# First norms before the lower bound, w_in's u columns as a transfer of their own, and row stores between the w_up loads

### Which function is being tuned?

```python
def trunk_layer(x, ...):                       # x is 2048 x 1024 per core (and 128 x 1024 sample rows)
    h = rmsnorm(x, ln1_g)
    proj = h @ w_in                            # 1024 x 2560, columns: u 256, q 512, fp 512, i 512, g 512, qx 256
    u, q, fp, i, g, qx = jnp.split(proj, SPLITS, axis=-1)
    o_pool, new_pool = pool_mixer(u, ...)      # trailing-window means
    o_hgrn, new_S = hgrn2_mixer(q, fp, i, g, S0, lb, onorm_g)   # gated recurrence, lb: lower bound of the gate
    o_x = cross_attn(qx, mem_k, mem_v)         # mem_k, mem_v = rmsnorm(memory) @ w_mem_kv
    x = x + jnp.concatenate([o_pool, o_hgrn, o_x], -1) @ w_out
    h = rmsnorm(x, ln2_g)
    a, b = jnp.split(h @ w_up, 2, axis=-1)     # 1024 x 5632
    x = x + (gelu(causal_conv3(a)) * b) @ w_down
```

### What does the change do?

ScalarE does the norms of tile 0 first, and then the tanh for lb; VectorE does tile 0's four norm products first, and then lb's arithmetic and the constants. w_in's first piece (columns 0 to 768) becomes two, 0 to 256 and 256 to 768. SyncE waits for the second of them before it issues sconv, memory's rows and all that follows. Near tile 3's end, w_up loads 0 and 1 are issued first, then the four row stores with loads 2 and 3 after stores 1 and 2, then loads 4 to 7. One semaphore (y_ln) is merged into another (y_rs).

```diff
         def pe_in_tile(t):
             pe.wait_ge(hT_set('n1', t, 3))
+            pe.wait_ge(d_wu(0))
+            for j in (0, 1):
+                pe_in(t, j)
             pe.wait_ge(d_win[0](0))
-            for j in (0, 1, 2, 3, 4, 5):
+            for j in (2, 3, 4, 5):
                 pe_in(t, j)
...
         def act_program():
-            act.wait_ge(lb_step(0))
-            act.e.activation(out=lbc[:, 8:12], in_=lbc[:, 8:12], func=AF.Tanh, scale=0.5).then_inc(lb_tanh.tick(0), 1)
             act_sq('n1', 0, 0)
...
             act_scale('n1', 0, 3)
+            act.wait_ge(lb_step(0))
+            act.e.activation(out=lbc[:, 8:12], in_=lbc[:, 8:12], func=AF.Tanh, scale=0.5).then_inc(lb_tanh.tick(0), 1)
...
             dve.e.tensor_sub(out=lbc[:, 8:12], in0=prm[:, 88:92], in1=prm[:, 92:96]).then_inc(lb_step.tick(0), 1)
+            for s in range(4):
+                dve_norm('n1', 0, s)
             dve.wait_ge(lb_tanh(0))
...
-            for s in range(4):
-                dve_norm('n1', 0, s)
             for t in range(4):
                 dve_tile(t)
...
             pool.wait_ge(d_x0[0](0))
-            for i, (a, b) in enumerate(((0, 768), (768, 1280), (1280, 1792), (1792, 2560))):
+            pool.e.dma_start(out=win[:, :, 0:256], in_=cols(w_in, 0, 256)).then_inc(d_wu.tick(0), 16)
+            for i, (a, b) in enumerate(((256, 768), (768, 1280), (1280, 1792), (1792, 2560))):
                 pool.e.dma_start(out=win[:, :, a:b], in_=cols(w_in, a, b)).then_inc(d_win[i].tick(0), 16)
...
+            sp.wait_ge(d_win[0](0))
             sp.e.dma_start(out=cst_tok[:], in_=sconv[:, :]).then_inc(d_sc.tick(0), 16)
             for s in range(2):
                 sp.e.dma_start(out=xmem[s][:], in_=mem[s * 128:(s + 1) * 128, :]).then_inc(d_mem.tick(s), 16)
...
             sp.wait_ge(v_mm(4, 0))
-            for r in range(5):
+            for r in range(2):
                 sp_up(r)
+            for s in range(4):
+                sp_x1(3, s)
+                if s in (1, 2):
+                    sp_up(s + 1)
+            sp_up(4)
             sp.wait_ge(mixh_set(3, 3)); sp.wait_ge(o_mm(3, 3)); sp.wait_ge(z_mm(3, 3))
             for r in range(5, 8):
                 sp_up(r)
-            sp_x1(3, 0)
-            sp_x1(3, 1)
-            sp_x1(3, 2)
-            sp_x1(3, 3)
```

More of the change, by code:

```diff
@@ L240, in program @@
         ah_T, ah_set = sig('ah_T'), sig('ah_set')
-        d_win = [sig('d_win%d' % i, 16) for i in range(4)]
+        d_wu = sig('d_wu', 16); d_win = [sig('d_win%d' % i, 16) for i in range(4)]
         d_wkv, d_wout = sig('d_wkv', 16), sig('d_wout', 16)
@@ L274, in program @@
         co_T, co_set, d_co = sig('co_T'), sig('co_set'), [sig('d_co%d' % i, 16) for i in range(2)]
-        dn_mm, xd_set, y_sq, y_ln, y_rs, y_set = sig('dn_mm'), sig('xd_set'), sig('y_sq'), sig('y_ln'), sig('y_rs'), sig('y_set')
+        dn_mm, xd_set, y_sq, y_rs, y_set = sig('dn_mm'), sig('xd_set'), sig('y_sq'), sig('y_rs'), sig('y_set')
         d_sp, d_ohs, d_ops = sig('d_sp', 16), [sig('d_ohs%d' % i, 16) for i in range(4)], sig('d_ops', 16)
@@ L1050, in act_y @@
             act.wait_ge(y_sq(t, s)); act.wait_ge(consts_set(0))
-            act.e.activation(out=stat[:, 40 + n % 4:41 + n % 4], in_=stat[:, 16 + n % 4:17 + n % 4], func=AF.Ln, bias=epsc).then_inc(y_ln.tick(t, s), 1)
-            act.wait_ge(y_ln(t, s))
+            act.e.activation(out=stat[:, 40 + n % 4:41 + n % 4], in_=stat[:, 16 + n % 4:17 + n % 4], func=AF.Ln, bias=epsc).then_inc(y_rs.tick(t, s, 'ln'), 1)
+            act.wait_ge(y_rs(t, s, 'ln'))
             if n >= 4:
```

### What does the profiler show before the change?

One profiled execution on the slowest core, in us unless ns is written; L12 is line 12 of the kernel. 1 busy time (PEld: TensorE's weight loads), 2 busy tenths in 40 slices (PEclk: granted clock), 3 DMA queues, 4 the chain that ended last, 5 costly groups with the idle time before them and its releaser, 6 DMA issues.

```text
span 989.7 us, 14382 instructions; the slowest of 8 cores (980.3 to 989.7 us)
## 1 busy us (share of the span) xinstructions
PE 820.6 (83%) x4728; PEld 405.4 (41%) x4812; DVE 538.7 (54%) x1009; ACT 464.8 (47%) x747; POOL 64.5 (7%) x91
## 2 busy tenths in 40 slices
PE   1777498698696878597468799999999999998996
PEld 1344244343342453253123344444444444444662
DVE  2353655755745654444685236674466725666453
ACT  5287467557638652264115334544246423331351
POOL 2014021010000020011240000000000000000000
PEclk9998699899988998798789899999999999999998
DMA  9949999999999989822757323010421013000012
GB/s 235 165 62 182 157 126 151 145 190 135 164 172 129 156 234 337 280 58 69 221 156 232 141 107 107 5 40 1 146 68 43 1 43 128 1 1 2 1 61 104
DMA packets 72024, 117.66 MB, mean 119 GB/s; under 512 B 3895, under 2 KB 49606, under 8 KB 70512
## 3 DMA queue, kind: packets, MB, share of 16 engines
q0 software_dynamic: 43104, 38.31, 30.5%
q1 hardware_dynamic: 28848, 78.43, 25.2%
HBM read 123.19 MB, written 44.95 MB: 170 GB/s over the span
## 4 chain that ended last, share of the span: by engine, by line
PE 59%; DMA 16%; ACT 9%; DVE 8%; issue 6%; SPq 1%; DVEq 0%; ACTq 0%; POOL 0%; POOLq 0%
PE ps L702 16%; PE ps L665 14%; PE ps L669 13%; PE ps L332 6%; DMA x_d<-sb_xr 5%; PE ps L470 3%; DMA sb_xn<-x_d 3%; PE ps L682 2%; DMA sb_win<-w_in 2%; DMA o_hgrn_s<-sb_S0f 1%; DMA sb_xn<-x_tok 1%; DMA sb_xr<-x_tok 1%; DVE sb_mixT L1231 1%; DVE sb_A L1181 1%; ACT sb_hb L760 1%
## 5 line engine op out<-in xcount | busy, mean ns | idle before, releaser
L669 PE MATMUL ps<-sb_hT,sb_wup 128*128 128x512 bf16 x691 | 168.4, 384 | 11.9 <-DVE sb_mT L1396 11.1
L665 PE MATMUL ps<-sb_hT,sb_wup 128*128 128x512 bf16 x682 | 170.8, 391 | 3.9 <-DVE sb_hT L1107 1.7
L1018 ACT ACTIVATE sb_cbuf<-ps,sb_prm 128x512 f32<-128x512 f32 x88 | 68.2, 776 | 194.9 <-PE ps L665 97.5
L702 PE MATMUL ps<-sb_wdn,sb_mT 128*128 128x512 bf16 x685 | 154.5, 383 | 1.4 <-issue 0.2
L332 PE MATMUL ps<-sb_hT,sb_win 128*128 128x512 bf16 x500 | 121.6, 404 | 20.4 <-DVE sb_hT L1107 10.7
L669 PEld LDWEIGHTS ps<-sb_hT,sb_wup 128*128 128x128 bf16 x704 | 69.5, 99 | 97.9 <-issue 18.3
L665 PEld LDWEIGHTS ps<-sb_hT,sb_wup 128*128 128x128 bf16 x704 | 69.2, 100 | 86.1 <-issue 10.9
L702 PEld LDWEIGHTS ps<-sb_wdn,sb_mT 128*128 128x128 bf16 x704 | 68.8, 99 | 81.5 <-issue 3.9
L332 PEld LDWEIGHTS ps<-sb_hT,sb_win 128*128 128x128 bf16 x512 | 52.3, 103 | 85.6 <-issue 32.6
L1410 DVE SCALAR_TENSOR_TENSOR sb_cbuf<-ps,sb_prm,sb_cbuf 128x510 f32<-128x510 f32 x88 | 65.9, 749 | 9.2
L1455 DVE TENSOR_TENSOR sb_xd<-ps,sb_xd 128x512 f32<-128x512 f32 x34 | 23.5, 691 | 85.6 <-PE ps L702 82.7
(11 more groups left out here) (239 smaller groups left out, 989.1 us busy)
## 6 DMA issues: line engine op xcount, KB each, us to landing
up_d<-w_up POOLq DMA_DIRECT2D x22, 512.0 KB, 67.8
sb_wup<-up_d SPq DMA_DIRECT2D x11, 1024.0 KB, 17.9
sb_xd<-x_d SPq DMA_DIRECT2D x17, 512.0 KB, 3.5
y_tok<-sb_xd SPq DMA_DIRECT2D x17, 512.0 KB, 2.6
sb_xn<-x_tok SPq DMA_DIRECT2D x16, 512.0 KB, 10.8
sb_xr<-x_tok SPq DMA_DIRECT2D x16, 512.0 KB, 12.7
x_d<-sb_xr SPq DMA_DIRECT2D x16, 512.0 KB, 12.8
sb_xm<-x_d SPq DMA_DIRECT2D x12, 512.0 KB, 3.9
```

The source lines that it names most:

```text
L665: ins = pe.e.matmul(pa[:, :], lhsT=wup[:, r, kk, o:o + 128], rhs=hT[:, kk, :], start=(kk == 0), stop=(kk == 7))
L669: ins = pe.e.matmul(pb[:, :], lhsT=wup[:, r, kk, 256 + o:256 + o + 128], rhs=hT[:, kk, :], start=(kk == 0), stop=(kk == 7))
L702: ins = pe.e.matmul(p[:, :], lhsT=m, rhs=wdn[:, kk, c * 512:(c + 1) * 512], start=(kk == 0), stop=(kk == 21))
L1018: act.e.activation(out=cbuf[j % 3][:], in_=banks.of('a', t, j)[:, :], func=AF.Identity, scale=cw(2, j), bias=cb(j)).then_inc(c_id.tick(t, ...
```

### How fast was the old version?

| what | value |
|---|---|
| time, median of 3 runs | 994.63 us (994.36 to 996.06) |
| the profiled execution: its time, its span | 990.69 us, 989.7 us |
| TensorE matmul busy | 820.6 us (83%) |
| VectorE, ScalarE busy | 538.7 us (54%), 464.8 us (47%) |
| TensorE busy in 0 to 25 us, 25 to 50 us | 4.49 us, 19.29 us |
| TensorE busy in 370 to 390, 390 to 410 us | 15.51 us, 9.15 us; granted clock 0.83, 0.77 |
| TensorE's idle time before L669 (w_up, b half), whole span | 11.9 us, of it 11.1 for DVE's L1396 |
| w_in pieces, issue to landing, median of two each | 29.0 us (768 columns), 27.2 us (512 columns) |
| first w_in piece, by the chain of waits | 11.58 to 30.47 us |
| DMA share in the first 15 of 40 slices | 0.9 or more in all but one |
| chain that ended last | PE 59%, DMA 16%, ACT 9%, DVE 8% |

### What was predicted before the run?

The prediction took the kernel as bound by TensorE (83% busy). It summed 994.6 - 4 (start) - 10.5 (gate) = 980 us, taken as 981, range 974 to 990.

### Faster or slower?

The edit saved 0.72% of the run time.

The kernel takes 987.92 us (median of 8 runs) against 994.52 us before (median of 8): ratio 0.9928, 95% interval 0.990 to 0.9956, 0.7% faster. Compared once more, it took 0.990 of the kernel before (0.9872 to 0.9927).

The account below looks back on a forecast made before the run.

Parts of the forecast that it names:

- This place: FFN's first gate product (L1396): row stores of s = 1 and 2 land by 391 us, before the gate wants them at 393.
- w_up load 2: Near tile 3's end: issued near 381 us under the change, wanted only near 404.
- The gate's term: First FFN gate product: 10.8 us stop plus 1.7 us slow matmuls returned, less 2 us; 10.5 us in the sum.
- sample work: Deduction at the FFN gate: 2 us taken off for sample work that waits on its own transfers (sb_Vs).
- The start's term: Tile 0's first input matmul: TensorE starts near 24 us, some 6 us earlier, of which 4 us is kept.
- the last w_in piece: Tile 0's input weights: last piece lands near 54 us, wanted at 56.9, so not all of the lead stays.
- later row loads: After the start: DMA is full up to 370 us, so these loads eat part of TensorE's lead.
- The way to the other side: w_up pieces 2 to 4, up to 20 us later, stall matmuls; start's lead lost; about 998 us; slower: chance 0.05.

### Why the time came out inside the range, and above its likeliest value

**The main cause of the gain.** The FFN's first gate product overwrites buffers whose row stores must have landed. Those stores were queued behind eight w_up loads of 1 MB and landed some 24 us after issue (median of three on core 6). With the stores put between the loads and nothing else changed, they land in 4.9 us, TensorE's wait for the gate falls from 9.7 to 0.3 us (mean of eight cores), and the kernel takes 0.9924 of its time before. Behind five loads they land in 17.3 us, and 2.2 us of the wait are left. With all eight loads left in front and only the start changed, the gate still stands 9.9 us. This place was foretold rightly, and so was that w_up load 2, now issued later, would stall nothing: no wait for sb_wup shows.

**The gate's term was too large.** I put 10.5 us: 10.79 of stop and 1.7 of slow matmuls on one core, less 2 for sample work. The stretch from the first w_up to the first w_down matmul became 7.5 us shorter with the stores alone, 6.3 and 6.4 with the whole change. Two things are in the difference. The core that the rows came from had one of the longer stops, 10.8 to 11.1 us, where the mean of eight is 9.7. And the giving back was 3.2 us, not 2, and at another place than I named: at the key loads (sb_kst), which waited 0 before, and not at the value loads (sb_Vs), whose 4.0 us became 3.7. The Trainium skill, "DMA: Bandwidth & Descriptors", section "Queues, rings and completion order", says that a DMA engine works through one ring in order and takes turns between rings. The trace agrees with both halves: on one core, stores in SyncE's queue behind its loads took 24.4 us, and key loads in GpSimd's queue got through beside w_up loads, but in 7.3 instead of 3.0 us.

**The start's term was right in size, 4 us, and wrong in its steps.** That the size came out is in part luck. I forecast TensorE's first input matmul near 24 us, with the norms 1.5 us earlier; it came at 22.2, a lead of 9.4 us, and the normalised rows were ready 2.4 us earlier (mean of eight cores). I kept 4 us of the lead, and the start alone is worth 4.3 us (ratio 0.9957). I gave two reasons for what would be lost: the last w_in piece, landing near 54 us as before and wanted at 56.9, and later row loads in full queues. The row loads took nothing to speak of: with the start alone the lead was already down to 1.0 us at tile 0's value matmuls, and from tile 1 (3.6 us) to the sample's input (3.2 us) it held. It was eaten by w_in's own later pieces, and not by the last alone. The step that failed is the one by which the last w_in piece would land near 54 us as before, while memory's rows leave w_in's way. They only move into the way of its later pieces: the last one landed at 60.3 us instead of 54.5 (mean of eight cores), and at 57.0 us with memory's rows issued at once, and the waits for w_in added up to 9.3 us where they had been 8.7. What kept some 4 us of the lead was ScalarE, a term that my sum did not have: its chain of table work in tile 0 needs only the columns up to fp and began 5.7 us sooner (one core), so that it ran while TensorE waited for w_in. Before, TensorE stood 4.7 us in tile 0 for what that chain delivers; with the start's part alone, 0.0 us. This is read from the waits in the traces; no kernel was run that changes it by itself. With memory's rows issued at once again, and the rest of the start's change kept, the first matmul came 3.0 us later, the values 3.2 us earlier, and the ratio was 0.9959, the same. So what the start brings does not hang on the deferral; it comes with the norms first and the split of the u columns, which were not run apart.

**The sum.** Forecast 981 us, measured 987.9. Alone, the start gave what I put down, and the stores 3 us (by the stretch of 7.5 us) less than the 10.5 of the gate's term; in the whole change the stretch gave 4 us less. That makes some 983 to 985 us. In the first profile the first w_up matmul came 2.2 us later than before in spite of the lead, after a wait for the last ln2 rows of 11.8 us against 6.9. Part of the rest is scatter: the single runs reach from 981.2 to 995.3 us, that wait was 9.7 us when the same kernel was profiled again, and its ratio was then 0.990, which on 994.5 us would be 984.6 us. The other part may be that the two places do not add up. By the mean span of the eight cores over several executions the start alone gives 4.4 us, the stores alone 7.7, and both together 10.0, so some 2 us are lost between them (three executions of the whole change, on another chip than the parts). Why is open.

**The way to the other side,** w_up pieces stalling the matmuls for longer than the gate did, did not come about. Something milder did, with another tile: key loads issued while w_up loads were under way took 7.3 us instead of 3.0. With loads 0 to 4 issued as early as before and the stores behind them, TensorE's wait for keys was still 2.9 us, so it does not come from loads 2 to 4 being late; whether it comes from loads 5 to 7, or from TensorE asking for its keys sooner, was not told apart.

### What carries over to other kernels?

A transfer whose landing frees a buffer should not be queued behind bulk loads that nobody needs yet; look for the wait that names a store, and count the bytes issued ahead of it in the same queue. Before moving a transfer "out of the way" of a casting load, look when the last piece that the stage needs lands: the moved bytes come back beside a later piece. A lead at the first matmul is not worth its size: here 9.2 us there were 1.0 us three pieces of weights later, and 3.6 us at the next tile, because a wait for another engine had gone. So read the lead stage by stage, with the waits that end each stage, and on all cores, before adding it to a sum.

### What did the runs show of the hardware that was not expected?

The DMA share says little about how much more fits in. In 12 to 20 us it was 1.07 at 268 GB/s with w_in's cast load and memory's rows together, and 0.90 at 103 GB/s with nearly the cast load alone (core 6; mean of eight 1.04 at 273 and 0.76 at 84). Even with the cast counted twice, by the float32 that it reads (an estimate, 206 GB/s), that is less. Plain loads with 4 KB rows made the cast load's first piece slower (11.8 instead of 6.3 us) and its last one no later (57.0 against 58.6 us).

Eight cores running the same program on data of the same shape issued the same row load (the last ln2 rows) between 350.8 and 369.8 us over the kernels here, and within one execution up to 14.8 us apart. The load then took 12.2 to 15.1 us, on the mean of eight cores, in the seven profiles. That spread is made in the first 360 us, where the DMA queues are full; the stage from w_down on is the same within 1.1 us on the means of all seven profiles (443.9 to 445.0 us). What spreads the cores in the first part was not tested.
